# Attention over the key and value cache: which operand of the value product TensorE holds, and where the two maps are added

**Profiler page.** One profiled execution on the slowest core, in us unless ns is written; L12 is line 12 of the kernel. 1 busy time (PEld: TensorE's weight loads), 2 busy tenths in 40 slices (PEclk: granted clock), 3 DMA queues, 4 the chain that ended last, 5 costly groups with the idle time before them and its releaser, 6 DMA issues.

```text
span 3551.3 us, 45000 instructions
## 1 busy us (share of the span) xinstructions
PE 3284.0 (92%) x18277; PEld 3075.1 (87%) x18277; DVE 1146.1 (32%) x1777; ACT 726.7 (20%) x1199; POOL 957.0 (27%) x449
## 2 busy tenths in 40 slices
PE   7999987979999999988899789899879999999996
PEld 6999877969999999986899456577869999999995
DVE  5100344152222222234200677522234222222225
ACT  4111342230000000023101566411231000000002
POOL 2323001343333333323333000000243333333332
PEclk8999778989999999998999899977799999999998
DMA  4121202101111111112113210153211111111111
GB/s 146 42 83 54 84 30 94 55 24 42 42 41 41 41 41 41 41 36 77 36 42 91 97 39 22 58 178 115 78 30 32 45 42 41 41 41 41 41 42 54
DMA packets 230817, 200.87 MB, mean 57 GB/s; under 512 B 8577, under 2 KB 193310, under 8 KB 230194
## 3 DMA queue, kind: packets, MB, share of 16 engines
q1 hardware_dynamic: 194402, 147.90, 13.5%
q10 hardware_dynamic: 36304, 51.46, 4.2%
HBM read 166.27 MB, written 33.06 MB: 56 GB/s over the span
## 4 chain that ended last, share of the span: by engine, by line
PE 76%; issue 14%; DVE 4%; ACT 2%; POOL 1%; POOLq 1%; DVEq 1%; DMA 0%; ACTq 0%; SPq 0%
PE PS L1581 22%; PE PS L1587 22%; PE PS L1585 22%; PE PS L1127 2%; PE PS L1094 1%; DVE F L2005 1%; PE PS L1105 1%; PE PS L1128 1%; PE PS L508 1%; PE PS L485 1%; DVE F L2018 1%; DVE XLO L1989 1%; POOLq L1507 0%; PE PS L493 0%; PE PS L1117 0%
## 5 line engine op out<-in xcount | busy, mean ns | idle before, releaser
L1581 PE MATMUL PS<-XHI,WHI 128*128 128x384 f32 x3672 | 845.6, 338 | 62.7 <-DVE XLO L1989 62.4
L1506 POOL TENSOR_TENSOR WHI<-WRAW,ZERO 128x1024 fp32r<-128x1024 f32 x197 | 373.6, 1897 | 1904.9 <-PE PS L1581 1875.3
L1585 PE MATMUL PS<-XLO,WHI 128*128 128x384 f32 x3672 | 838.9, 336 | 0.0
L1587 PE MATMUL PS<-XHI,WLO 128*128 128x384 f32 x3672 | 838.6, 336 | 0.0
L1581 PEld LDWEIGHTS PS<-XHI,WHI 128*128 128x128 f32 x3672 | 656.8, 189 | 73.0 <-issue 56.0
L1585 PEld LDWEIGHTS PS<-XLO,WHI 128*128 128x128 f32 x3672 | 659.7, 189 | 0.0
L1587 PEld LDWEIGHTS PS<-XHI,WLO 128*128 128x128 f32 x3672 | 659.0, 189 | 0.0
L1508 POOL TENSOR_TENSOR WLO<-WRAW,WHI 128x1024 fp32r<-128x1024 f32 x197 | 487.5, 2474 | 28.1
L2048 DVE TENSOR_TENSOR F<-F,PS 128x1152 f32<-128x1152 f32 x176 | 238.2, 1353 | 460.4 <-PE PS L1587 460.4
L2033 DVE TENSOR_TENSOR HF<-PS,SG 128x1152 f32<-128x1152 f32 x44 | 59.7, 1357 | 668.3 <-PE PS L1587 668.3
L1863 ACT ACTIVATE HHI<-HF 128x1152 fp32r<-128x1152 f32 x44 | 51.4, 1169 | 1060.6 <-DVEq L2034 1060.6
(11 more groups left out here) (284 smaller groups left out, 2737.9 us busy)
## 6 DMA issues: line engine op xcount, KB each, us to landing
WRAW<-in_ffn_w_in_dram SPq DMA_DIRECT2D x88, 512.0 KB, 3.8
WRAW<-in_ffn_w_out_dram SPq DMA_DIRECT2D x44, 512.0 KB, 3.6
KC<-in_cache_k_dram SPq DMA_DIRECT2D x16, 1024.0 KB, 7.0
VC<-in_cache_v_dram SPq DMA_DIRECT2D x16, 1024.0 KB, 5.1
WRAW<-in_mlstm_w_in_dram SPq DMA_DIRECT2D x24, 512.0 KB, 3.8
xs_scratch<-F ACTq DMA_DIRECT2D x2, 4608.0 KB, 13.3
F<-xs_scratch ACTq DMA_DIRECT2D x2, 4608.0 KB, 13.9
WRAW<-in_kv_w_dram SPq DMA_DIRECT2D x16, 512.0 KB, 3.9
```

Of the source, the lines that this page charges most:

```text
L1506: pool.tensor_tensor(WHI[par][:, :, :], WRAW[par][:, :, :], bc(bc(ZERO[:, 0], KT), P), ALU.add)
L1581: mm = pe.matmul(out[:, c, :], wh, rhs_hi[:, chunk(c)], start=first, stop=False)
L1585: pe.matmul(out[:, c, :], wh, rhs_lo[:, chunk(c)], start=False, stop=False)
L1587: mm = pe.matmul(out[:, c, :], wl, rhs_hi[:, chunk(c)], start=False, stop=last)
```

**Starting point.**

- time, median of 3: 3546.78 us (3543.9 to 3556.37)
- span of the profiled execution: 3551.3 us
- PE busy, whole span: 3284.0 us (92%)
- DVE, ACT, POOL busy: 1146.1, 726.7, 957.0 us
- cached attention's loop: 2300.0 to 2504.7 us of the span

**Reference program.**

```python
# layer 1, running streams: q, new keys/values and a cache of PAST_LEN = 512 frames
k_all = concatenate([cache_k, new_k], axis=1)       # (8, 528, 8 heads, 2 maps, 64)
v_all = concatenate([cache_v, new_v], axis=1)       # (8, 528, 8 heads, 128)
s = einsum('bqhjd,bkhjd->bhjqk', q, k_all) * 64 ** -0.5 + bias
p = softmax(s, axis=-1)                              # one softmax for each map j
a = p[:, :, 0] - lam * p[:, :, 1]                    # the two maps, subtracted
o = einsum('bhqk,bkhe->bqhe', a, v_all)
```

**Patch.** The turned probabilities of one head (`PTC`, 128x32) become the stationary operand, and 128 columns of values stream; the four heads lie in four column groups, and the output has query rows on partitions. The scale by reciprocal sum and lambda moves from the exponentials (128x528) to that output (128x128, into `ON`). A new product of `ON` with a 0/1 matrix of 64 columns adds the two maps and turns the result back; DVE copies it out. On PE the new product for m-2 stands behind scores(m); on DVE the copies of the keys stand ahead of the wait for the exponentials.

```diff
+    r = np.arange(P)
+    c[r, C_SUM + r // 32 * SL + r % SL] = 1.0
...
             def s_turn(m):
-                pe.wait_ge(s_c, m + 1)
-                if m:
-                    pe.wait_ge(s_od, m)
+                pe.wait_ge(s_e, m + 1)
                 for t in range(4):
                     pe.transpose(PS[:, 6, t * P:(t + 1) * P], PSM[:, tile(t)], ident)
+                if m:
+                    pe.wait_ge(s_on, m)
                 pe.transpose(PS[0:SL, 7, 0:P], PSM[:, PAST:PAST + SL], ident).then_inc(s_pt, 1)
 
             def s_values(m):
                 pe.wait_ge(s_pta, m + 1)
                 pe.wait_ge(s_ptd, m + 1)
+                if m:
+                    pe.wait_ge(s_od, m)
                 pe.wait_ge(vc_landed[m % 4], 32 * (m // 4 + 1))
+                for t in range(4):
+                    for h in range(4):
+                        r0 = 32 * h
+                        pe.matmul(PS[r0:r0 + 32, 7, P:2 * P], PTC[:, t, r0:r0 + 32], VC[m % 4][:, t, h, :], start=t == 0,
+                                  stop=False, tile_position=(0, r0))
                 for h in range(4):
-                    out = PS[:, 7, P + 32 * h:P + 32 * h + 32]
-                    for t in range(4):
-                        pe.matmul(out, VC[m % 4][:, t, h, :], PTC[:, t, 32 * h:32 * h + 32], start=t == 0, stop=False)
-                    mm = pe.matmul(out, VNW[m % 4][:, h, :], PTN[:, 32 * h:32 * h + 32], start=False, stop=True)
+                    r0 = 32 * h
+                    mm = pe.matmul(PS[r0:r0 + 32, 7, P:2 * P], PTN[:, r0:r0 + 32], VNW[m % 4][:, h, :], start=False,
+                                   stop=True, tile_position=(0, r0))
                 mm.then_inc(s_o, 1)
+
+            def s_sum(m):
+                pe.wait_ge(s_on, m + 1)
+                pe.wait_ge(s_ptd, min(m + 2, NM))
+                pe.matmul(PS[:, 7, 2 * P:2 * P + 64], ON[:, :], CST[:, C_SUM:C_SUM + 64], start=True, stop=True
+                          ).then_inc(s_ot, 1)
 
             s_keys(0)
             pe.wait_ge(q_z, 2)
             for m in range(NM):
                 s_scores(m)
+                if m >= 2:
+                    s_sum(m - 2)
                 if m + 1 < NM:
                     s_keys(m + 1)
                 if m:
                     s_values(m - 1)
                 s_turn(m)
+            s_sum(NM - 2)
             s_values(NM - 1)
+            s_sum(NM - 1)
...
+            def s_scale(m):
+                dve.wait_ge(s_o, m + 1)
+                if m:
+                    dve.wait_ge(s_ot, m)
+                dve.tensor_scalar(ON[:, :], PS[:, 7, P:2 * P], stat(m, 8), LAM[:, 6:7], ALU.mult, ALU.mult).then_inc(s_on, 1)
+
             def s_out(m):
                 b, hg = m // 2, m % 2
-                dve.wait_ge(s_o, m + 1)
-                o = PS[:, 7, P:2 * P].rearrange("p (h j q) -> p h j q", j=2, q=SL)
-                dve.tensor_copy(OSUM[:, :, :], o[:, :, 1, :])
-                dve.drain()
-                dve.tensor_tensor(F1[:, 4 * hg:4 * hg + 4, SEQ + b * SL:SEQ + (b + 1) * SL], o[:, :, 0, :], OSUM[:, :, :],
-                                  ALU.add).then_inc(s_od, 1)
+                dve.wait_ge(s_ot, m + 1)
+                dve.tensor_copy(F1[:, 4 * hg:4 * hg + 4, SEQ + b * SL:SEQ + (b + 1) * SL],
+                                PS[:, 7, 2 * P:2 * P + 64].rearrange("p (h q) -> p h q", q=SL)).then_inc(s_od, 1)
 
             s_keys(0)
             for m in range(NM):
...
                 dve.tensor_reduce(stat(m, 2), s[:, 0:PAST - P], AX_X, ALU.max)
                 dve.drain()
                 dve.scalar_tensor_tensor(stat(m, 4), stat(m, 0), stat(m, 2), NEG[:, 0:1], ALU.max, ALU.mult).then_inc(s_m_, 1)
+                if m >= 2:
+                    s_out(m - 2)
+                if m + 1 < NM:
+                    s_keys(m + 1)
                 dve.wait_ge(s_e, m + 1)
                 dve.reciprocal(stat(m, 8), stat(m, 6))
                 dve.drain()
-                dve.tensor_scalar(PSM[:, :], PSM[:, :], stat(m, 8), LAM[:, 6:7], ALU.mult, ALU.mult).then_inc(s_c, 1)
-                if m + 1 < NM:
-                    s_keys(m + 1)
                 if m:
-                    s_out(m - 1)
+                    s_scale(m - 1)
                 dve.wait_ge(s_pt, m + 1)
                 dve.tensor_copy(PTN[:, :], PS[0:SL, 7, 0:P]).then_inc(s_ptd, 1)
                 dve.drain()
+            s_out(NM - 2)
+            s_scale(NM - 1)
             s_out(NM - 1)
+            dve.drain()
```

More of the change, by code:

```diff
@@ L55 @@
 C_REVS = C_REV + P
-C_N = C_REVS + P
+C_SUM = C_REVS + P
+C_N = C_SUM + 64
 def constants():
@@ L284, in build @@
         PTN = r("PTN", [SL, P])
-        OSUM = r("OSUM", [P, 4, SL])
+        ON = r("ON", [P, P])
         SQS = QZ[:, 0:4].rearrange("p b h q -> p (b h q)")
@@ L888, in build @@
         s_e = sem("s_e")
-        s_c = sem("s_c")
+        s_on = sem("s_on")
+        s_ot = sem("s_ot")
         s_pt = sem("s_pt")
```

**Outcome.** Faster: a run takes 3.3% less time than it did.

The changed kernel took 3433.57 us (median of 4, 3431.64 to 3435.28), the kernel before 3547.36 beside it. The ratio is 0.9672, interval 0.966 to 0.9683: some 114 to 116 us less, more than twice the 49 forecast.

What follows compares the result with a forecast made beforehand. PE's own order of work bounds cached attention; sixteen steps of 9.4 us give 150 against 204.7, plus about 5 for the longer last step: about 49 us less, 3498 us, range 3474 to 3526.

Steps and rivals of the forecast that it cites:

- What bounds the loop: Cached attention, 204.7 us with PE busy 192.0: PE's own order of work sets the 16 steps; DMA, share 0.41, has room.
- The value products: Value products in each loop step: four column groups work side by side, ten rounds about 2.3 us at the lower clock.
- The clock: Loop of cached attention: with less dense work the clock stays mostly low, key transposes up to 3.49 us, a step 9.4.
- The 11.2 us step: One loop step of the kernel before, read as a step in which the clock is high, against about 12.7 each.
- Waits: Turn in each step: new scale and copies hide behind keys and transposes, except some tenths; turn and waits 1.6 us.
- The named way to the other side: Value products: four groups don't overlap at 128 columns, 40 instructions take 8.5 us, step near 15.7, 3590 us; slower 0.04.

**Why the prediction was wrong in size.**

**What bounds the loop: right.** The forecast took PE's own order of work for the limit of cached attention. The gain lies there: the loop went from 208.3 to 93.3 us, 115 us, and the kernel became 114 to 116 us faster. DMA had the room that the forecast gave it, but only just: its share of the loop went from 0.41 to 0.90, and to 1.04 and more in every 4 us from 2310 to 2370 us, with PE still busy throughout.

**The value products: right.** The forecast read from the scores that four column groups work side by side, and gave the 40 product instructions of a step 2.3 us at the lower clock, half of it at the higher (its ten rounds of 0.25 us make 2.5, and its sum takes 2.2). They took 1.42 us, at the higher one, against 5.3 before at the same clock. Going head by head instead of group by group, with the same instructions, they took 5.29 us and the kernel 3493.5 us in place of 3433.6: the side-by-side work is worth about 60 us at the high clock, and the exchange of operands without it leaves the products as long as they were. The Trainium skill, TensorEngine Tiling (Array Packing), section Performance Considerations, advises for streams of few columns to exchange the stationary and the streaming operand and to tile the columns, by a factor of 4 for 32 columns. The trace agrees: 5.3 to 1.42 is a factor of 3.7.

**The clock: the step that failed.** The forecast said that with less dense work the clock would mostly stay low, and so put a step at 9.4 us and the loop at 155. The step took 5.40, at a granted clock of 1.00 from 2298 us on: scores 1.06 us where 1.96 stood, 0/1 product 0.27 for 0.4, keys 1.85 for 3.2, value products 1.42 for 2.2, turn and waits 0.81 for 1.6. The differences make up the missing 65 us (16 x 4.0 = 64). The forecast had it the wrong way round. The old value products were what let the clock fall: each streamed 32 columns behind a load of 128x128, and at 2334 us of the trace of before the clock fell in the middle of them, with PE busy and its next wait more than 4 us away. The mean clock of 0.69 was taken as a property of the loop, instead of being traced to the work in which it fell. The 11.2 us step that the forecast called one with a high clock was a mixed one: the clock was 0.50 until 2354 us, during the scores of 1.96 us, and 1.00 only from 2355 to 2361 us.

**Main cause, shown by putting parts back.** The gain comes from two effects of the new value products: they keep the clock up in the whole loop (about 50 us), and they run side by side in the column groups (about 58 us). With the old value products alone put back into the changed kernel it took 3543.7 us, against 3547 to 3549 before: scale, 0/1 product and order of work bring 0.2% with those products. That loop ran at a mean clock of 0.69, with PE busy and not waiting while the clock fell. With the same loads of 128x128 but 128 columns streamed instead of 32, the clock was 0.99 and the time 3502.6 us: four times the columns, 41 us less. With 128x32 loads, 128 columns, head by head, 0.99 and 3493.5 us. The old products and those head by head are equally long at the high clock (5.3 us a step), so the 50 us between these two kernels are the clock. So the gain of about 116 us (the ratio's 0.0328 of 3548) splits along this path into about 8 us from the rest of the change, 50 from the clock that long streams hold and 58 from the column groups. On another path the shares would differ, since the worth of the groups is measured here at the high clock.

**Waits: as forecast, a small term.** The forecast had the scale and copies hide behind keys and transposes, but for some tenths. The last transpose waits some 0.2 us for DVE in a step. With the scale and DVE's order put back as before, this grew to 0.41, a step to 5.58 us, the loop by 2.1 us and the median to 3438.4 us; so that part is worth some 2 to 5 us. Nor was the old wait of 0.71 us ahead of the turn needed for the low clock: the mean was the same 0.69 with the old products and no wait there, and it stayed at 1.00 with the new products and a wait of 0.41. Whether a wait of 0.71 us would lower it beside the new products was not tried. The Trainium skill, TensorE: Matmul & The Clock Gate, section HAM oscillation — how this bites in real kernels, explains a clock that falls again and again by waits for DMA between bursts of products. Here the measurement differs: it fell with PE busy in short streams (2350 us of the run with the old products, no PE wait from 2344 to 2358 us).

**The named way to the other side** (no overlap at 128 columns, 3590 us) didn't come about. When the overlap was taken away by the order, the time was 3493.5 us, not 3590: its price, too, was reckoned at the low clock, 0.21 us an instruction where 0.13 was measured. (By its own step of 15.7 us, 16 steps and 5 us more, that time would be about 3598.)

**What to carry to other kernels.**

Where the granted clock is below 1.00 in a stage, look in windows of a microsecond for what PE was doing when it fell: a product with a short stream behind a large load can show PE as busy and cost the clock for the scores and transposes around it as well. Exchange the operands so that the long side streams, put the small ones into column groups, and let consecutive products go to different groups: the order alone was worth 60 us here. A forecast of such a change needs two sums, one at each clock, and a row that says which is likelier.

**What the runs showed of the hardware that was not expected.**

- A product with 128 columns streamed instead of 32, with the same 128x128 load, made the kernel 41 us faster (3543.7 to 3502.6), because the clock in the loop went from 0.69 to 0.99.
- Head by head, 128x32 loads with 128 columns took 1.32 us for a head's ten instructions, the same as 128x128 loads with 32 columns at the same clock (1.34). With 128x128 loads and 128 columns it was 1.50. In turns among the four groups all four heads together took 1.42.
- The profile shows no room left on DMA: its share in the loop is 0.90, at 319 GB/s, but 1.04 to 1.06, at 369 to 385 GB/s, from 2310 to 2370 us, and a 1 MB block of keys lands in 10.0 us where it took 7.0. PE is busy in all of the 64 us from 2306 to 2370, so it waits for no load there; whether a still shorter step would make it wait was not tried.
